# Prompt attention: where the next head's row-maximum products stand between the blocks of the current head

## The chip, the cores and the metric

The kernel runs on one core of a Trainium2 chip. The metric is the device time of one execution in microseconds (us). Before the change three executions took 2024.40, 2025.45 and 2025.91 us; the median is 2025.45. One more execution was profiled, and all rows below come from that one.

## The reference, cut to what matters

One step of a hybrid encoder layer is computed for a prompt of 2048 frames and for 32 new frames of a running stream. The change touches only the prompt's attention, with 8 heads of width 64:

```python
def _fox_attention(q, k, v, cq, ck, q_offset):
    ...
        logits = jnp.einsum('bqhd,bkhd->bhqk', qblk, k, preferred_element_type=jnp.float32) * scale
        logits = logits + cblk.swapaxes(1, 2)[..., None] - ck_t[:, :, None, :]
        mask = k_pos[None, :] <= pblk[:, None]
        logits = jnp.where(mask, logits, -jnp.inf)
        probs = jax.nn.softmax(logits, axis=-1)
        return jnp.einsum('bhqk,bkhd->bqhd', probs.astype(v.dtype), v)
```

The softmax needs the maximum of each row of logits. After attention come the output gate (silu of z_B), two projections, a merge and a layer norm.

## The kernel before, in words

A first stage (`front`) does the input norm and projections. A second (`rest`) does the prompt's attention, the sample's attention, the merge and the output norm, each with its own instruction list on every engine. The engines run in order and meet only through semaphores.

**Attention of one head.** The 2048 queries are four groups q of 512 columns, the keys 16 blocks kb of 128. Causality leaves 4q + 4 key blocks for group q, so a head has 40 iterations, numbered st = 0 to 39: st 0 to 3 are group 0, 4 to 11 group 1, 12 to 23 group 2, 24 to 39 group 3. The last four blocks of a group lie on the diagonal and have 512, 384, 256 and 128 columns. In iteration st TensorE does, in this order: `scores` of iteration st + 3 (two products, L1531 and L1532, and on the diagonal a mask product L1534), the units of this iteration (below), and `values` of iteration st (three products, L1546 to L1548, the high and low parts of the probabilities by the high and low parts of v). ScalarE takes the exponential twice (L1608 to `p`, L1609 to the rounded `p_hi`), VectorE forms `p_lo` by a subtraction (`low`, L1639). `values(st)` waits for `low(st)`. Four score banks and rings of four let this run ahead by three.

**Units.** The row maxima of a head are computed while the head before it runs. A unit (i, c) is one product of query block i with up to 512 keys (L1560; where it touches the diagonal a mask product L1563 is added), and VectorE reduces it to one column of maxima (`at_piece_max`, L1646). There are 40 units for a head, 24 of full width and 16 masked ones that are 128, 256, 384 or 512 wide. They use two banks in turn, so TensorE's unit u waits until VectorE has read unit u - 2. After unit 39 VectorE does `whole_max` (L1653, L1655, L1657); at iteration `TURN` TensorE transposes the result (L1568) once it is there, ScalarE copies it, and SyncE's queue puts it into the next head's operand. In iteration st VectorE does `low` of st + 1, then the iteration's units, then at some iterations `take` (L1665, a copy of an output bank) or `invert` (L1629, at st = 9). Units 0 to 39 go with heads 0 to 6; the last head has none. The maxima of head 0 itself are computed in the first stage.

**Finishing of the head before.** From the second head on, GpSimd scales (L1699) and gates (L1704) the previous head's output by quarters and forms its low part (L1708). ScalarE rounds a quarter (`upper`, L1592) behind the exponentials of iterations 23, 27, 31 and 35, and GpSimd's L1708 waits for it. The order on GpSimd is scale 0, gate 0, scale 1; low 0, gate 1, scale 2; low 1, gate 2, scale 3; low 2, gate 3; low 3. The first scale waits for a DMA that starts from `invert`.

**What sets where units stand** is `step_units(st)`: units st * 4 // 3 up to (st + 1) * 4 // 3, so the pattern 1, 1, 2 through iterations 0 to 29 and none in 30 to 39, wherever the blocks are wide or narrow.

Of the kernel before, what the change touches and what calls it, by code (L numbers as in the profile page):

```python
# [154 lines left out]
NU = len(UNITS)  # L155
# [1160 lines left out]
def rest(nc, held, s, g_out, lead, cache_k, cache_v, causal, blocks, wpa_tiles, wpb_tiles, w_out, ln_out, y_prompt, y_sample):  # L1316
    with ExitStack() as ctx:
        att = prompt_attention(nc, held, s, lead, causal)
        sam = sample_attention(nc, held, s, att, cache_k, cache_v, blocks)
        mrg = merge(nc, held, s, g_out, att, sam, wpa_tiles, wpb_tiles)  # L1320
# [37 lines left out]
def prompt_attention(nc, held, s, lead, causal):  # L1358
    st_ = Stage()
    with ExitStack() as ctx:  # L1360
# [24 lines left out]
        m_bank = [pb(f"m{i}") for i in range(2)]  # L1385
# [20 lines left out]
        steps = [(q, kb) for q in range(NQ) for kb in range(4 * q + 4)]  # L1406
# [3 lines left out]
        NU = len(units)  # L1410
        LEAD = 3

        def step_units(st):
            return range(min(NU, st * 4 // 3), min(NU, (st + 1) * 4 // 3))

        INVERT = 9
        FINISH = {20 + 4 * q + x + x // 2: (q, x) for x in range(3) for q in range(NQ)}
        FINISH_LOW = {st + 5: q for st, (q, x) in FINISH.items() if x == 0}
        TURN = 31

        def used(h, slots, per):
            return per * (h // slots + (1 if h % slots else 0))
# [93 lines left out]
        def tensor(pe):  # L1516
            def scores(h, b, st):
                q, kb = steps[st]
                d = max(0, kb - 4 * q)
                keys, cols = slice(kb * P, (kb + 1) * P), slice(d * P, QW)  # L1520
                asked = slice(q * QW + d * P, (q + 1) * QW)
                if st == 0:
                    if h == 1:
                        pe.wait_ge(ones_set, 6)
                    if h:
                        pe.wait_ge(main_in[b], used(h, 2, 96))
                        pe.wait_ge(m_in[h % 3], used(h, 3, 32))
                pe.wait_ge(p_done, NS * h + st + 1)
                bank = s_bank[st % RING]
                diagonal = kb >= 4 * q  # L1530
                pe.matmul(bank[:, cols], ks[:, b, keys], qs[:, b, asked], start=True, stop=False)  # L1531
                last = pe.matmul(bank[:, cols], km[h % 3][:, keys], qm[h % 3][:, asked], start=False, stop=not diagonal)  # L1532
                if diagonal:
                    last = pe.matmul(bank[:, d * P:(d + 1) * P], eye_b[:, :], mask_b[:, :], start=False, stop=True)  # L1534
                last.then_inc(s_done, 1)

            def values(h, b, st):
                q, kb = steps[st]
                d = max(0, kb - 4 * q)
                cols = slice(d * P, QW)  # L1540
                if kb == 0:
                    pe.wait_ge(o_read, NQ * h + q + 1)
                pe.wait_ge(lo_done, NS * h + st + 1)
                r = st % RING
                o = o_bank[q % 2][:, cols]
                pe.matmul(o, v_hi[:, b, kb, :], p_hi[:, r, cols], start=(kb == 0), stop=False)  # L1546
                pe.matmul(o, v_hi[:, b, kb, :], p_lo[:, r, cols], start=False, stop=False)  # L1547
                pe.matmul(o, v_lo[:, b, kb, :], p_hi[:, r, cols], start=False, stop=(kb == 4 * q + 3))\  # L1548
                  .then_inc(pv_done, 1)

            def unit(h, b, u, bank):
                i, c = units[u]
                end = min((c + 1) * QW, (i + 1) * P)
                width = end - c * QW
                if u == 0:
                    pe.wait_ge(max_in[h % 3], used(h, 3, 48))
                    if h > 1:
                        pe.wait_ge(rows_done, h - 1)
                pe.wait_ge(unit_read, NU * (h - 1) + u + 1)
                last = pe.matmul(bank[:, 0:width], qm[h % 3][0:HD + 2, i * P:(i + 1) * P], km[h % 3][0:HD + 2, c * QW:end],  # L1560
                                 start=True, stop=(c < i // 4))
                if c == i // 4:
                    last = pe.matmul(bank[:, width - P:width], mask_b[:, :], eye_b[:, :], start=False, stop=True)  # L1563
                last.then_inc(unit_done, 1)

            def turn(h):
                pe.wait_ge(split, h)
                pe.transpose(m_bank[0][0:2 * NB, 0:P], neg_max[:, :].bitcast(F32), eye[:, :]).then_inc(turned, 1)  # L1568

            def head(h, b, more=True, ahead=True):  # L1570
                for st in range(NS):
                    if st + LEAD < NS:
                        scores(h, b, st + LEAD)
                    elif ahead:
                        scores(h + 1, 1 - b, st + LEAD - NS)
                    if more:
                        for u in step_units(st):
                            unit(h + 1, 1 - b, u, m_bank[u % 2])
                        if st == TURN:
                            turn(h + 1)  # L1580
                    values(h, b, st)

            for st in range(LEAD):
                scores(0, 0, st)
            for h in range(H):
                head(h, h % 2, h < H - 1, h < H - 1)
# [9 lines left out]
        def scalar(act):  # L1596
# [5 lines left out]
            def probs(h, st):  # L1602
                q, kb = steps[st]
                cols = slice(max(0, kb - 4 * q) * P, QW)
                r = st % RING
                act.wait_ge(s_done, NS * h + st + 1)
                act.wait_ge(pv_done, NS * h + st + 1)
                act.activation(p[:, r, cols], s_bank[r][:, cols], ACT.Exp, scale=SCALE)  # L1608
                act.activation(p_hi[:, r, cols], s_bank[r][:, cols], ACT.Exp, scale=SCALE).then_inc(p_done, 1)  # L1609

            def copy_rows(h):
                act.wait_ge(turned, h)
                if h > 1:
                    act.wait_ge(m_in[(h - 1) % 3], used(h - 1, 3, 32))
                act.activation(neg_rows[:, :], m_bank[0][0:2 * NB, 0:P], ACT.Copy).then_inc(rows_done, 1)

            for h in range(H):
                for st in range(NS):
                    probs(h, st)
                    if h < H - 1 and st == TURN + 1:  # L1620
                        copy_rows(h + 1)
# [11 lines left out]
        def vector(dve, sam):  # L1633
# [33 lines left out]
            def head(h, b, more=True):  # L1667
                for st in range(NS):
                    if st + 1 < NS:
                        low(h, st + 1)  # L1670
                    elif more or not b:
                        low(h + 1, 0)
                    if more:
                        for u in step_units(st):
                            unit(h + 1, u, m_bank[u % 2])
                            if u == NU - 1:
                                whole_max(h + 1)
                    if st - 2 in ends[:-1]:
                        take(h, b, ends.index(st - 2))
                    if b and st == 1:  # L1680
                        take(h - 1, 1 - b, NQ - 1)
                    if st == INVERT and h:
                        invert(dve, h - 1)
                if b:
                    take(h, b, NQ - 1)
# [27 lines left out]
        def gpsimd(pool, sam):  # L1713
# [7 lines left out]
            for h in range(1, H):  # L1721
                for st in range(NS):
                    if st in FINISH_LOW:
                        lower(pool, h - 1, 1 - h % 2, FINISH_LOW[st])
                    if st in FINISH and FINISH[st][1] < 2:
                        (scale, gate)[FINISH[st][1]](pool, h - 1, 1 - h % 2, FINISH[st][0])

        st_.sync, st_.tensor, st_.scalar, st_.vector, st_.gpsimd = sync, tensor, scalar, vector, gpsimd
    return st_

# [820 lines left out]
```

## Time and profile before

| what | value |
|---|---|
| median of three executions | 2025.45 us |
| the profiled execution's own time | 2026.13 us |
| its span, first to last instruction | 2024.3 us |
| around the span | 1.8 us |
| TensorE, VectorE, ScalarE, GpSimd busy | 94%, 63%, 43%, 17% of the span |
| TensorE's mean granted clock | 0.985 |
| prompt attention | from 1121.5 to 1576 us of the span |

Busy shares are averages over stages with different limits. A row of a timeline gives the start, the duration, engine, line, operation and what was idle before it and why. TensorE's products overlap, so what one costs is the distance from its start to the next start, not its duration. VectorE's instructions overlap a little too: one of 0.68 us is followed 0.60 us after its start.

### The profile page before, as it was taken

To read this page: it belongs to the slowest core of one execution; us is meant where nothing else is said; L and a number is where in the kernel's file an instruction comes from. 1 tells how busy PE (TensorE), PEld (TensorE's weight loads), DVE (VectorE), ACT (ScalarE), POOL (GpSimd) and SP (SyncE) were. 2 spreads that over 40 slices of the span, in tenths; PEclk is the share of its full clock that TensorE was granted. 3 is DMA by queue.
4 is the path that set the end of the run, shared out by engine and by line. 5 is a ranking of instruction groups with operands and counts; after the bars stand their busy time and mean duration, and the time that the engine had idled before them with its cause. 6 is when DMAs were issued, how large, how long until landed. Compare 5 with 4: busy or idle time off the path is not lost. (4 is left out here: it accounts for less than half of the span.)

```text
span 2024.3 us, 28791 instructions
## 1 busy us (share of the span) xinstructions
PE 1897.1 (94%) x10726; PEld 1734.2 (86%) x10726; DVE 1266.9 (63%) x2067; ACT 866.9 (43%) x1546; POOL 352.5 (17%) x241
## 2 busy tenths in 40 slices
PE   2899999999999999999999699999999889999997
PEld 2899999999999999999989577777777789997885
DVE  7688888955455465454645588889997432234454
ACT  4354555534343343433323477676668700111111
POOL 4000101000010100000000202333324632332222
PEclk9999999999999999999999799999999899999999
DMA  5489888868878896879887625556554596664432
GB/s 178 170 293 326 285 300 307 292 224 299 292 284 292 281 300 206 300 245 308 258 267 240 136 43 106 112 126 126 121 100 134 178 362 235 216 190 132 147 125 81
DMA packets 272750, 435.99 MB, mean 215 GB/s; under 512 B 63236, under 2 KB 139156, under 8 KB 268476
## 3 DMA queue, kind: packets, MB, share of 16 engines
q1 hardware_dynamic: 272612, 434.16, 68.1%
q8 instruction: 86, 1.41, 0.3%
q14 instruction: 52, 0.43, 0.1%
HBM read 285.18 MB, written 148.78 MB: 214 GB/s over the span
## 5 line engine op out<-in xcount | busy, mean ns | idle before, releaser
L740 ACT ACTIVATE fr_wq<-fr_raw 128x512 fp32r<-128x512 f32 x288 | 177.9, 625 | 207.4 <-PE fr_d L607 135.4
L1639 DVE TENSOR_TENSOR at_p_lo<-at_p,at_p_hi 128x512 fp32r<-128x512 f32 (+1 forms) x320 | 229.3, 725 | 45.4 <-ACT at_p_hi L1609 44.9
L1608 ACT ACTIVATE at_p<-at_s 128x512 f32<-128x512 f32 (+1 forms) x320 | 170.5, 533 | 122.6 <-PE at_s L1532 75.1
L605 PE MATMUL fr_b<-fr_xh,fr_wq 128*128 128x348 f32 x576 | 189.8, 329 | 21.1 <-DVE fr_u L1151 14.6
L605 PE MATMUL fr_a<-fr_xh,fr_wq 128*128 128x348 f32 x576 | 187.7, 326 | 18.9 <-ACT fr_p L836 17.1
L991 DVE TENSOR_TENSOR fr_wq<-fr_raw,fr_wq 128x512 fp32r<-128x512 f32 x288 | 192.8, 684 | 9.9 <-ACT fr_wq L740 6.2
L605 PE MATMUL fr_c<-fr_xh,fr_wq 128*128 128x348 f32 x576 | 187.2, 325 | 2.3 <-DMA fr_wq<-w_mixed 2.3
L606 PE MATMUL fr_a<-fr_xl,fr_wq 128*128 128x348 f32 x576 | 187.0, 325 | 0.0
L607 PE MATMUL fr_b<-fr_xh,fr_wq 128*128 128x348 f32 x576 | 186.8, 324 | 0.0
L606 PE MATMUL fr_b<-fr_xl,fr_wq 128*128 128x348 f32 x576 | 186.6, 324 | 0.0
L607 PE MATMUL fr_a<-fr_xh,fr_wq 128*128 128x348 f32 x576 | 186.4, 324 | 0.0
L606 PE MATMUL fr_c<-fr_xl,fr_wq 128*128 128x348 f32 x576 | 185.6, 322 | 0.0
L607 PE MATMUL fr_c<-fr_xh,fr_wq 128*128 128x348 f32 x576 | 185.2, 322 | 0.0
L1646 DVE TENSOR_REDUCE at_piece_max<-at_m 128x1 f32<-128x512 f32 (+2 forms) x280 | 162.8, 601 | 22.1 <-PE at_m L1563 16.5
L1609 ACT ACTIVATE at_p_hi<-at_s 128x512 fp32r<-128x512 f32 (+1 forms) x320 | 169.5, 530 | 0.0
L1145 DVE TENSOR_TENSOR fr_res<-fr_c,fr_u 128x348 f32<-128x348 f32 x72 | 37.4, 519 | 184.2 <-PE fr_c L607 184.1
L1546 PE MATMUL at_o<-at_p_hi,at_main 128*128 128x512 f32 (+1 forms) x320 | 131.1, 410 | 3.8 <-DVE at_p_lo L1639 3.8
L605 PEld LDWEIGHTS fr_b<-fr_xh,fr_wq 128*128 128x128 f32 x576 | 109.7, 190 | 25.6 <-issue 17.9
L605 PEld LDWEIGHTS fr_a<-fr_xh,fr_wq 128*128 128x128 f32 x576 | 109.3, 190 | 19.5 <-issue 19.5
L1531 PE MATMUL at_s<-at_main 128*128 128x512 f32 (+1 forms) x320 | 118.3, 370 | 8.0 <-ACTq L1597 8.0
L1560 PE MATMUL at_m<-at_km,at_qm 66*128 66x512 f32 (+2 forms) x280 | 104.8, 400 | 17.8 <-DVE at_piece_max L1646 8.9
L1532 PE MATMUL at_s<-at_qm,at_km 68*128 68x512 f32 (+1 forms) x320 | 117.9, 369 | 0.0
(315 smaller groups left out, 4697.5 us busy)
## 6 DMA issues: line engine op xcount, KB each, us to landing
fr_wq<-w_mixed SPq DMA_DIRECT2D x192, 512.0 KB, 5.4
fr_raw<-w_tiles SPq DMA_DIRECT2D x96, 512.0 KB, 5.5
w_mixed<-fr_wq SPq DMA_DIRECT2D x96, 512.0 KB, 4.6
mg_gates<-merge_gates SPq DMA_DIRECT2D x40, 416.0 KB, 3.9
fr_raw<-w_tiles SPq DMA_DIRECT2D x48, 256.0 KB, 5.2
merge_gates<-fr_res SPq DMA_DIRECT2D x32, 348.0 KB, 6.8
mixed<-mg_mixed SPq DMA_DIRECT2D x40, 208.0 KB
ln_h<-h_rows SPq DMA_DIRECT2D x16, 512.0 KB, 5.6
```

Source lines behind the costliest of these rows:

```text
L605: pe.matmul(to, wh[:, idx, k, :], xh[:, idx, k, :], start=first, stop=False, skip_group_check=skip)
L606: pe.matmul(to, wh[:, idx, k, :], xl[:, idx, k, :], start=False, stop=False, skip_group_check=skip)
L607: last = pe.matmul(to, wl[:, idx, k, :], xh[:, idx, k, :], start=False, stop=end, skip_group_check=skip)
L740: act.activation(wh[:, idx], operand(i, idx), ACT.Copy).then_inc(w_hi[idx], 1)
L991: dve.tensor_tensor(wl[:, idx], operand(i, idx), wh[:, idx].bitcast(F32), ALU.subtract).then_inc(w_lo[idx], 1)
L1531: pe.matmul(bank[:, cols], ks[:, b, keys], qs[:, b, asked], start=True, stop=False)
L1532: last = pe.matmul(bank[:, cols], km[h % 3][:, keys], qm[h % 3][:, asked], start=False, stop=not diagonal)
L1546: pe.matmul(o, v_hi[:, b, kb, :], p_hi[:, r, cols], start=(kb == 0), stop=False)
L1608: act.activation(p[:, r, cols], s_bank[r][:, cols], ACT.Exp, scale=SCALE)
L1609: act.activation(p_hi[:, r, cols], s_bank[r][:, cols], ACT.Exp, scale=SCALE).then_inc(p_done, 1)
L1639: dve.tensor_tensor(p_lo[:, r, cols], p[:, r, cols], p_hi[:, r, cols].bitcast(F32), ALU.subtract)\
L1646: dve.tensor_reduce(piece_max[:, i, c:c + 1], bank[:, 0:width], AX_X, ALU.max)\
```

## The change

The number of units of an iteration now depends on its block: one for the blocks up to and with the first diagonal one (512 wide), two beside the 384 and 256 wide blocks, three beside the 128 wide one. The third of three is issued on TensorE after `values`, the first two before it, as before. That makes 8, 12 and 16 units for groups 0, 1 and 2, and the last four units stand in iterations 24 to 27; iterations 28 to 39 have none. `TURN` goes from iteration 31 to 30. VectorE's list takes the same `step_units`; its code is otherwise unchanged. Nothing is added or removed.

```diff
+        beside = [1 + (kb > 4 * q) + (kb == 4 * q + 3) for q, kb in steps]
+
         def step_units(st):
-            return range(min(NU, st * 4 // 3), min(NU, (st + 1) * 4 // 3))
+            return range(min(NU, sum(beside[:st])), min(NU, sum(beside[:st + 1])))
...
-        TURN = 31
+        TURN = 30
...
                     if more:
-                        for u in step_units(st):
+                        for u in step_units(st)[:2]:
                             unit(h + 1, 1 - b, u, m_bank[u % 2])
                         if st == TURN:
                             turn(h + 1)
                     values(h, b, st)
+                    if more:
+                        for u in step_units(st)[2:]:
+                            unit(h + 1, 1 - b, u, m_bank[u % 2])
```

## Rows read from the trace of the kernel before

**Rows 1.** Two stretches: length; busy PE, PEld, DVE, ACT, POOL; clock; DMA share, GB/s.
```profile
1135.00:1188.00 53.00, 53.00 (x268) 41.51 (x267) 44.79 (x87) 36.71 (x78) 0.00 (x0) 0.98 0.40 77
...
1245.10:1302.30 57.20, 54.99 (x275) 41.66 (x274) 51.75 (x88) 39.32 (x86) 17.19 (x12) 1.00 0.54 112
```

**Rows 2.** Waits of TensorE in 1245 to 1302: total us, times, longest.
```profile
PEld at_m L1560 <- DVE at_piece_max L1646: 4.0, 6, 0.9
```

**Rows 3.** Waits of TensorE in 1135 to 1188, the first head.
```profile
PEld at_m L1560 <- DVE at_piece_max L1646: 0.6, 3, 0.3
```

**Rows 4.** Timeline of GpSimd, 1206 to 1232.
```profile
1208.67 1.29 POOL L1699 TENSOR_TENSOR at_y<-at_y,at_rcp_all 64x512 f32<-64x512 f32 x1 [76.09 <-DMA at_rcp_all<-rcps]
...
1218.33 1.28 POOL L1708 TENSOR_TENSOR at_y_lo<-at_y,at_y_hi 64x512 fp32r<-64x512 f32 x1 [5.00 <-ACT at_y_hi L1592]
```

**Rows 5.** Timeline of VectorE, 1208 to 1232.
```profile
1209.00 1.50 DVE L1639 TENSOR_TENSOR at_p_lo<-at_p,at_p_hi 128x512 fp32r<-128x512 f32 x1
1210.43 0.54 DVE L1646 TENSOR_REDUCE at_piece_max<-at_m 128x1 f32<-128x384 f32 x1
...
1217.40 0.54 DVE L1639 TENSOR_TENSOR at_p_lo<-at_p,at_p_hi 128x384 fp32r<-128x384 f32 x1
...
1218.67 1.23 DVE L1639 TENSOR_TENSOR at_p_lo<-at_p,at_p_hi 128x256 fp32r<-128x256 f32 x1
```

**Rows 6.** Timeline of all engines, 1245 to 1251.
```profile
1246.89 0.23 PE L1563 MATMUL at_m<-at_eye_b,at_mask_b 128*128 128x128 bf16 x1
...
1247.16 0.42 DVE L1646 TENSOR_REDUCE at_piece_max<-at_m 128x1 f32<-128x256 f32 x1 [0.20 <-PE at_m L1563]
...
1247.51 0.28 DVE L1639 TENSOR_TENSOR at_p_lo<-at_p,at_p_hi 128x128 fp32r<-128x128 f32 x1
...
1248.22 0.48 PE L1560 MATMUL at_m<-at_km,at_qm 66*128 66x512 f32 x1
...
1248.59 0.36 PE L1546 MATMUL at_o<-at_p_hi,at_main 128*128 128x256 f32 x1
...
1249.02 0.40 PE L1531 MATMUL at_s<-at_main 128*128 128x512 f32 x1
...
1249.52 0.68 DVE L1639 TENSOR_TENSOR at_p_lo<-at_p,at_p_hi 128x512 fp32r<-128x512 f32 x1
...
1249.73 0.22 PE L1546 MATMUL at_o<-at_p_hi,at_main 128*128 128x128 f32 x1
...
1250.01 0.45 PE L1531 MATMUL at_s<-at_main 128*128 128x512 f32 x1
...
1250.12 0.68 DVE L1646 TENSOR_REDUCE at_piece_max<-at_m 128x1 f32<-128x512 f32 x1
```

**Rows 7.** Timelines of VectorE, GpSimd and TensorE around the transposition, 1231.8 to 1241.
```profile
1234.09 1.02 DVE L1655 TENSOR_SCALAR at_neg_max<-at_row_max 128x16 fp32r<-128x16 f32 x1
...
1233.79 1.28 POOL L1704 TENSOR_TENSOR at_y<-at_y,at_zb 64x512 f32<-64x512 f32 x1
...
1235.37 0.28 PE L1568 MATMUL at_m<-at_eye,at_neg_max 128*32 128x128 f32 x1 [0.25 <-DVE at_neg_max L1657]
...
1235.97 0.50 PE L1546 MATMUL at_o<-at_p_hi,at_main 128*128 128x512 f32 x1 [0.32 <-DVE at_p_lo L1639]
```

**Rows 8.** Timeline of TensorE, 1206 to 1232: start, us, instruction.
```profile
1212.86 0.50 PE L1560 MATMUL at_m<-at_km,at_qm 66*128 66x512 f32 x1 [0.51 <-DVE at_piece_max L1646]
...
1216.86 0.22 PE L1531 MATMUL at_s<-at_main 128*128 128x128 f32 x1
...
1230.20 0.40 PE L1531 MATMUL at_s<-at_main 128*128 128x512 f32 x1
...
1231.60 0.39 PE L1531 MATMUL at_s<-at_main 128*128 128x512 f32 x1
```

**Rows 9.** Timelines of VectorE and of GpSimd from 1258 and 1259.
```profile
1259.05 0.24 DVE L1629 RECIPROCAL at_rcp<-at_sums 128x16 f32<-128x16 f32 x1
...
1265.93 1.29 POOL L1699 TENSOR_TENSOR at_y<-at_y,at_rcp_all 64x512 f32<-64x512 f32 x1 [25.22 <-DMA at_rcp_all<-rcps]
```

## The prediction

> **What bounds the kernel now.** I read the stretches of attention first. A whole head in the middle takes 57.2 us, and TensorE is busy in 55.0 of them; the first head, from where it runs freely, fills 53.0 of 53.0 [rows 1]. TensorE issues the same products for both, so its stream alone is about 53 us, and what the later heads have beyond it is waiting. The waits name it: in the later head TensorE's weight loads wait six times for VectorE's read of a maximum bank, 4.0 us in all; in the first head three times, 0.6 us [rows 2, 3]. What differs is GpSimd, which works 17.2 us in a later head and not at all in the first [rows 1]. So the change can win at most the waiting of six heads, 6 x 4.2 = 25 us, and what the first head waits. It can't make TensorE's stream shorter.
>
> The timelines then say how GpSimd comes in. It starts L1699 at 1208.67 for 1.29 us; VectorE's L1639, begun at 1209.00, takes 1.50 us instead of 0.68 and ends 0.54 behind GpSimd's end [rows 4 to 6]. The reduction right after it takes its usual 0.54 at 384 columns (as the L1639 of 384 does, 1217.40) [rows 5]. So the two engines take turns with two-input work; reductions are not held. The arithmetic on the maxima is held too: L1655 has 16 columns and takes 1.02 us, from 1234.09 to the end of GpSimd's L1704 (1233.79 + 1.28 = 1235.07), and the transposition and the next `values` start late behind it [rows 7].
>
> The Trainium skill ("GPSIMD Engine Reference", Key points) says that GpSimd shares its SBUF interfaces with VectorE, against its instructions with two SBUF inputs or in a 2-port mode. The trace agrees: L1639 and L1655 are held, L1646, which reads one PSUM bank, is not. By this rule moving units cannot change how much VectorE is held, only when, and the forecast below takes it so.
>
> **The prices.** An iteration with full blocks and one unit is 1231.60 - 1230.20 = 1.40 us on TensorE [rows 8]. Two scores and a full unit are 1249.73 - 1249.02 = 0.71, so a full unit is 0.24; the three `values` of 128 columns are 1250.01 - 1249.73 = 0.28; a masked unit costs 0.37 at 512 columns (1248.59 - 1248.22), of which 0.12 is the mask and the slower start behind it; masked `values` of 256 columns are 1249.02 - 1248.59 = 0.43, so 0.35 without it [rows 6]. A second unit right behind an unmasked one costs about 0.31 (an estimate: 0.24 and the 0.07 slower start). On VectorE a 512 wide `low` or reduction is followed 0.60 later (1249.52 to 1250.12), a 256 wide one 0.35 later (1247.16 to 1247.51) [rows 6]; 0.20 and 0.47 for 128 and 384 follow from 0.28 and 0.54 less the same 0.08 [rows 5, 6]. The mask of a unit starts 0.27 before its reduction (1246.89, 1247.16) [rows 6]; for an unmasked full one I take 0.45 from its start.
>
> The 40 units, their masks, reductions and waits are all there as before. No DMA is added, and SyncE's list has the same order.
>
> **Where the units go.** On full blocks 4/3 units cost VectorE 0.60 + 0.80 = 1.40 per iteration against TensorE's 1.40 + 0.08 = 1.48: no reserve. With one it is 1.20 against 1.40, which gives 0.2 back per iteration, and `low` may be 1.3 late before `values` waits (2.8 us from a unit's iteration to the `values` two later, less 1.5 of VectorE's own work). On the diagonal it is the reverse. Take group 1, iterations 8 to 11, units 12 to 19 plus unit 20 in iteration 12, all of it on VectorE: 0.47 + 0.60; 0.35 + 0.60 + 0.20 and `invert` 0.16; 0.20 + 1.20; 0.60 + 0.35 + 0.60 + 0.60. In iterations 10 and 11 that is 3.55 us, and TensorE has 1.28 (scores 0.47, units 0.24 + 0.24 or 0.31, values 0.35) and 1.45 (0.47, 0.16 for a masked 256, 0.31, values 0.28, third unit 0.24) = 2.73. Only two banks lie between. Counted from iteration 10's start at 0: units 15 and 16 are issued at 0.47 and 0.78, read until 1.60 and 2.20; unit 18 could be issued at 1.99 and waits 0.27 for the read of 16; `values` follows, and unit 19 could go 0.59 after 18 and waits 0.35 for the read of unit 17, which stands behind `low(12)` and ends at 3.14. So group 1 costs 0.6 us that was not there. Group 0 goes the same way with smaller units: unit 6 waits 0.34 and unit 7 0.21, so 0.55.
>
> Group 2 meets GpSimd. Its first three instructions (burst A) start 6.9 us behind `invert` (1259.05 to 1265.93 in the second later head) [rows 9]. `invert` comes 0.9 later than before, so A begins at iteration 14.5, just after iteration 13's extra `take`, and stretches `low(15)`, `low(16)` and `low(17)`. I get `values` waits of 0.5, 0.2 and 0.1, some 1.05 us with their slower starts. Before, A cost 1.2 (the wait at 1212.86 and what stands around it [rows 8]): the reserve of one-unit iterations is eaten by the backlog. Burst B starts 1.47 after the scores of block 23 (1216.86 to 1218.33) [rows 4, 8], that is in iteration 21. There VectorE begins `low(22)` 1.31 after the same scores (unit 28 issued at 0.22, ready at 0.67, read until 1.31), 0.16 before GpSimd. Then `low(23)` and `low(24)` are held, 0.9 and 0.3, with 2, 2 and 3 units around them: units 32, 33, 34 wait 0.1, 0.07 and 0.3, and unit 35, issued after `values(23)`, waits 0.8 for the read of 33. B costs 1.4, before 1.3 with five units. Burst C falls on iterations 25 to 29: `low(28)` is held 0.6, and `whole_max`, now in iteration 27, meets scale 3 as it met gate 2 before; TensorE doesn't stop at the transposition, two iterations away, but `values(29)` waits 0.85. With burst D 0.25 more, C and D cost 1.15 against 2.1 before (units 1.0, transposition and `values` 1.1, [rows 7]).
>
> The sum for a later head: 0.55 + 0.6 + 1.05 + 1.4 + 1.15 = 4.75 against 4.2 + 0.4 = 4.6 before (0.4: my reading of the first head's own waits out of the 0.6 of [rows 3]). That is +0.15 to +0.2, six times, +1.1. The first head has no GpSimd work: 0.55 + 0.6 + 0.6 for its three groups, less the 0.4 that goes, +1.35. Together +2.5 us, or 2028.6 for an execution like the profiled one (2026.13: span 2024.3 and 1.8 around it). The profiled one was 0.7 over the median, so 2028.
>
> The bounds of what no row shows, the waits of the new order: none at all would be -4.6 x 6 - 0.4 = -28; every burst as dear as the dearest now (2.1 for C and D) and the diagonals as above is 3 x 2.1 + 1.15 = 7.45 per head, +17 and +1.4. The value comes from the walk above, which goes by the nearest rows.
>
> The Trainium skill ("VectorE: DVE Perf Modes", The DRAIN you can't avoid) has the next VectorE instruction wait until the one before has left the pipe, which reads as no overlap: 0.68 from start to start. The rows have 0.60 [rows 6], so the measurement decides. By the rule iterations 10 and 11, with seven such instructions, would cost 0.5 more per diagonal, some +10 us over 7 heads, 2038.
>
> **The rivals.**
> 1. Exchange, as summed: 2028, own range 2024 to 2033. Chance 0.47.
> 2. Faster: the one-unit iterations keep their reserve. For it speaks 1.20 against 1.40, and that A now meets one unit where it met two; against it the backlog of iterations 11 to 13. If A costs 0.3 instead of 1.05 and B's third unit finds its bank read (0.8 less), a head is 1.55 shorter than in my sum: 2028 - 6 x 1.55 = 2019. Chance 0.2.
> 3. Slower: in iteration 21 GpSimd is first. The place is `low(22)`, the margin 0.16 us; behind GpSimd it ends 1.2 later, units 29 to 32 queue behind it, and TensorE waits 0.7 more in units 31 and 32. It decides from the point where unit 28 is read later than 1.47 after the scores of block 23. 2028 + 6 x 0.7 = 2032; if it also loses `low(27)` (a tie in my walk), another 0.5 a head, 2035. Chance 0.27.
> 4. It does nothing: TensorE is 96% busy in a head and the waits only move, heads stay at 57.2: 2025.5. Chance 0.06.
>
> **How the numbers follow.** 0.2% is 4 us, about what a measurement of this kernel can tell from no change. Faster (under 2021.4) holds nearly all of rival 2: 0.18. Slower (over 2029.5) holds rival 3 and the upper quarter of the first: 0.34. Same holds the rest, 0.48. The range is 2018 to 2035: it takes in rivals 2 and 3 and leaves their ends out.
>
> **What would show it.** The period of a middle head, 57.2 now, is 57.3 to 57.5. The first head is longer by 1.3. TensorE waits for `at_piece_max` in iterations 3 and 11 in every head, the first too, where it doesn't now; the dearest is the third unit of iteration 23. The wait at the transposition is gone, one at `values` of iteration 29 is there. L1655 stays near 1 us or is half that. If iterations 3 and 11 show no wait, the two-bank argument is wrong and the kernel is faster; if the `low` of iteration 21 takes over 1 us, rival 3 holds.

## The result: slower by 0.8%, forecast slower by 0.1%

The changed kernel took 2039.86 us (median of 5; 2038.05 to 2047.28) against 2025.91 us of the kernel before beside it (median of 5; 2024.40 to 2028.36): a ratio of 1.0078, 95% interval 1.0056 to 1.0100. The forecast was 2028, range 2018 to 2035. The sign of the likeliest case was right, its size was not, and the time lies over the range.

The page of the profile after, its first lines:

```profile
span 2038.0 us, 28791 instructions
...
PE 1912.4 (94%) x10726; PEld 1746.6 (86%) x10726; DVE 1265.1 (62%) x2067; ACT 867.2 (43%) x1546; POOL 358.4 (18%) x241
```

As many instructions as before, in 13.7 us more. Two heads of it, as stretches (columns as in [rows 1]):

```profile
1251.20:1308.90 57.70, 55.37 (x276) 42.25 (x275) 50.83 (x88) 39.50 (x87) 18.86 (x12) 1.00 0.52 111
1366.60:1427.10 60.50, 58.28 (x275) 44.52 (x275) 51.93 (x88) 39.65 (x87) 17.83 (x12) 0.94 0.51 106
```

The first answers to the 57.20 of [rows 1]; the second was 56.4 long in the profile before and is 60.5 here, at a granted clock of 0.94. The length of every head, from the start of one head's fourth `scores` to the next one's (worked out from the start times of that product in the two traces):

```
head               0      1      2      3      4      5      6
before         63.72  57.20  57.27  56.87  56.40  57.23  57.26
after          65.30  59.03  57.68  57.77  60.50  58.69  59.11
half speed (us)    -    3.4      -      -    6.8    3.4    3.4   at iterations 23, 24
```

The last row is how long TensorE's clock was granted at 1.2 instead of 2.4 GHz around those iterations; before there was no such stretch in heads 1 to 7. The 13.7 us of the two profiled executions come apart so: 2.7 stand before attention, in code that the change doesn't touch; 1.6 in head 0; 4.0 are what six heads would take at the 57.7 of the two without a fall (6 x (57.7 - 57.04), the mean before); 6.5 are what heads 1, 4, 5 and 6 take beyond that; the rest of the kernel is 1.1 shorter.

The 2.7 us go with the clock too: between 62 and 1110 us it was granted at 1.2 GHz for 20.5 us in this execution and for 10.2 us in the one before. Over all 18 profiled kernels of this case, whose code is the same there, it was 6.8 to 27.3 us, and the fourth `scores` of head 0 start at 1122.3 and 1122.5 us in the two with 6.8 and at 1131.4 in the one with 27.3. So whether a fall comes at a given place differs from execution to execution, and one profile alone says little about one head.

**What the trace confirms.** TensorE in head 2, iteration 3 (timeline: start, us, instruction):

```profile
1255.92 0.23 PE L1565 MATMUL at_m<-at_eye_b,at_mask_b 128*128 128x128 bf16 x1
1256.28 0.50 PE L1562 MATMUL at_m<-at_km,at_qm 66*128 66x512 f32 x1
...
1256.79 0.28 PE L1550 MATMUL at_o<-at_p_hi,at_main 128*128 128x128 f32 x1
1257.08 0.38 PE L1562 MATMUL at_m<-at_km,at_qm 66*128 66x256 f32 x1
```

(L1562 is the unit, L1565 its mask; L1548 to L1550 are `values`, L1644 is `low`, L1651 the reduction, L1660 the small instruction on the maxima, L1597 and L1620 are ScalarE's `upper` and copy.) A mask is followed 0.04 later where nothing waits; unit 6 comes 0.36 after it, so it waited 0.32. Unit 7 comes 0.29 after the last `values`, and 0.06 would do: 0.23. Forecast were 0.34 and 0.21. Iteration 11 takes 2.21 us in every head; the waits in it are 0.31 and 0.36, forecast 0.27 and 0.35.

**What it doesn't.** Around iteration 24 of head 4, in stretches of 7 us:

```profile
1396.00:1403.00 7.00, 6.03 (x29) 4.23 (x27) 7.00 (x12) 4.24 (x10) 3.94 (x3) 1.00 1.08 206
1403.00:1410.00 7.00, 6.84 (x19) 5.26 (x20) 5.18 (x9) 2.78 (x6) 2.39 (x2) 0.52 1.20 223
```

In the first, VectorE works without a gap (7.00 of 7.00), TensorE is held up for 1 us of 7; in the second its clock is 0.52 of full speed, and it gets 19 products done where it had 29. The full speed comes back at 1410.1, just behind that stretch: `scores` are 0.43 apart at 1407.41 and 0.23 at 1410.29.

```profile
1407.41 0.63 PE L1533 MATMUL at_s<-at_main 128*128 128x512 f32 x1
1407.84 0.63 PE L1534 MATMUL at_s<-at_qm,at_km 68*128 68x512 f32 x1
...
1410.29 0.40 PE L1534 MATMUL at_s<-at_qm,at_km 68*128 68x512 f32 x1
1410.52 0.39 PE L1562 MATMUL at_m<-at_km,at_qm 66*128 66x512 f32 x1
```

The same head shows the third rival. GpSimd begins L1713 at 1397.85, VectorE's `low(22)` comes at 1397.91 and takes 1.51 us:

```profile
1397.85 1.28 POOL L1713 TENSOR_TENSOR at_y_lo<-at_y,at_y_hi 64x512 fp32r<-64x512 f32 x1 [2.88 <-ACT at_y_hi L1597]
...
1397.91 1.51 DVE L1644 TENSOR_TENSOR at_p_lo<-at_p,at_p_hi 128x256 fp32r<-128x256 f32 x1
```

In head 2 the two started at the same time, 1282.46, and there it was GpSimd that waited (1.56 instead of 1.28):

```profile
1282.46 1.56 POOL L1713 TENSOR_TENSOR at_y_lo<-at_y,at_y_hi 64x512 fp32r<-64x512 f32 x1 [4.14 <-ACT at_y_hi L1597]
...
1282.46 0.41 DVE L1644 TENSOR_TENSOR at_p_lo<-at_p,at_p_hi 128x256 fp32r<-128x256 f32 x1
```

GpSimd's first three instructions of a head (burst A) went the other way: they cost less than forecast. VectorE's `low(15)` to `low(17)` of head 2 take 1.18, 1.17 and 1.17 us; the three held ones of the same burst in the kernel before take 1.57, 1.30 and 1.16. GpSimd's first instruction waits instead, 2.13 us where it took 1.29 [rows 9]. The kernel before, then the one after:

```profile
1266.20 1.57 DVE L1639 TENSOR_TENSOR at_p_lo<-at_p,at_p_hi 128x512 fp32r<-128x512 f32 x1
```

```profile
1272.80 2.13 POOL L1704 TENSOR_TENSOR at_y<-at_y,at_rcp_all 64x512 f32<-64x512 f32 x1 [25.95 <-DMA at_rcp_all<-rcps]
...
1274.31 1.18 DVE L1644 TENSOR_TENSOR at_p_lo<-at_p,at_p_hi 128x512 fp32r<-128x512 f32 x1
```

Iterations 16 to 19 take 5.77 us there and 5.57 in head 0, which has no GpSimd work: 0.2 us, where 1.05 was forecast.

And two waits of `values`, 0.65 us at iteration 32 and 0.4 at 33 in each later head (some 1.2 us with their slower starts), were forecast as 0.25. ScalarE there, in head 2:

```profile
1295.04 0.59 ACT L1614 ACTIVATE at_p_hi<-at_s 128x512 fp32r<-128x512 f32 x1
1297.77 0.27 ACT L1620 ACTIVATE at_neg_rows<-at_m 32x128 f32<-32x128 f32 x1 [2.14 <-PE at_m L1570]
1297.94 0.62 ACT L1597 ACTIVATE at_y_hi<-at_y 64x512 fp32r<-64x512 f32 x1
1298.46 0.57 ACT L1613 ACTIVATE at_p<-at_s 128x512 f32<-128x512 f32 x1
```

Exponential 31 is done at 1295.63; then ScalarE stands 2.14 us at its copy of the maxima, which waits for the transposition, then does `upper` of quarter 2, and only then exponential 32.

### The profile page after: what moved, and what is told of

Its sections match the earlier page's. It is cut to its first block and busy times, and to the rows that moved or that the text cites. A ratio compares the mean times of both kernels' runs of the same rounds, so it can differ in the third digit from the quotient of the medians.

```text
span 2038.0 us, 28791 instructions
## 1 busy us (share of the span) xinstructions
PE 1912.4 (94%) x10726; PEld 1746.6 (86%) x10726; DVE 1265.1 (62%) x2067; ACT 867.2 (43%) x1546; POOL 358.4 (18%) x241
## 5 line engine op out<-in xcount | busy, mean ns | idle before, releaser
L1644 DVE TENSOR_TENSOR at_p_lo<-at_p,at_p_hi 128x512 fp32r<-128x512 f32 (+1 forms) x320 | 227.6, 724 | 52.5 <-ACT at_p_hi L1614 51.7
L605 PE MATMUL fr_b<-fr_xh,fr_wq 128*128 128x348 f32 x576 | 190.9, 331 | 20.7 <-DVE fr_u L1151 14.8
L1651 DVE TENSOR_REDUCE at_piece_max<-at_m 128x1 f32<-128x512 f32 (+2 forms) x280 | 163.7, 604 | 29.5 <-PE at_m L1565 15.9
L1548 PE MATMUL at_o<-at_p_hi,at_main 128*128 128x512 f32 (+1 forms) x320 | 131.1, 410 | 7.9 <-DVE at_p_lo L1644 7.9
L1562 PE MATMUL at_m<-at_km,at_qm 66*128 66x512 f32 (+2 forms) x280 | 110.0, 411 | 15.4 <-DMA at_km<-forget_rows 7.5
```

Source lines behind the costliest of these rows:

```text
L605: pe.matmul(to, wh[:, idx, k, :], xh[:, idx, k, :], start=first, stop=False, skip_group_check=skip)
L1644: dve.tensor_tensor(p_lo[:, r, cols], p[:, r, cols], p_hi[:, r, cols].bitcast(F32), ALU.subtract)\
L1651: dve.tensor_reduce(piece_max[:, i, c:c + 1], bank[:, 0:width], AX_X, ALU.max)\
```

## The experiments

Each ran beside the kernel before on the same chip; ratios are to that, with 95% intervals. Executions of one kernel spread by some 10 us here, so beside the median the length of the heads 1 to 6 is given. Where the clock doesn't fall they lie within 0.9 us of each other at worst (56.40 to 57.27 before) and within 0.01 at best (free_before). Each kernel has one profile, so a head's clock is known from six heads of one execution.

**Parts of the change.** Four kernels: the transposition alone, group 2 alone, groups 0 and 1 alone, and all three units ahead of `values`.

```diff
turn30       -        TURN = 31                                  (of the kernel before)
             +        TURN = 30
group2       +        beside = [(1 + (kb > 4 * q) + (kb == 4 * q + 3)) if q == 2
             +                  else (st + 1) * 4 // 3 - st * 4 // 3 for st, (q, kb) in enumerate(steps)]   (TURN 31)
group01      +        beside = [(1 + (kb > 4 * q) + (kb == 4 * q + 3)) if q < 2 else 1 if q == 2
             +                  else (st + 1) * 4 // 3 - st * 4 // 3 for st, (q, kb) in enumerate(steps)]   (TURN 31)
third_first  -                        for u in step_units(st)[:2]:       (of the changed kernel)
             +                        for u in step_units(st)[:3]:
```

> The kernel before with the transposition at iteration 30 instead of 31, units where they were. Theory (waits for the two banks on the diagonal, GpSimd's holds around iteration 23, and the half-speed clock behind them): this part does nothing, TensorE already waits for the maxima at iteration 31, so it waits the same time one iteration earlier; 2024 to 2028 us, head periods 57.2 +- 0.3, one half-speed stretch inside attention at most. Rival (the earlier transposition is what costs): 2030 or more, with a wait of TensorE for at_neg_max of over 1.5 us a head.

Measured: 2030.92 us, ratio 1.0020 (1.0004 to 1.0037). Heads 57.3 to 57.9, 0.6 more than before on average, and no fall of the clock in them; iterations 30 to 33 take 6.7 us instead of 5.9. The expectation of no cost was wrong, and the rival's mechanism isn't there either (TensorE's own wait for L1657 is 0.5 us). The waits of ScalarE name it:

```profile
ACT at_neg_rows L1615 <- PE at_m L1568: 2.9, 1, 2.9
```

With the copy one exponential earlier, it and `upper` both stand behind exponential 31, and `values` 32 and 33 wait 1.0 us as in the changed kernel.

> The kernel before, with only group 2's 16 units (iterations 12 to 23) placed by width, 1 each and 2, 2, 3 at the end. Theory: this is where GpSimd holds VectorE, so most of the loss comes back: TensorE waits at iterations 22 to 24 for some 2 us, the clock falls to half in several heads, 2032 to 2040 us, mean granted clock under 0.983. Rival (what costs is the number of units beside narrow blocks in every group alike, the clock is chance): one of three groups, so a third of the 14 us, 2030 us.

Measured: 2035.49 us, 1.0048 (1.0033 to 1.0062), as expected. The half-speed stretches are there, at iterations 23 and 24 of four heads (6.8, 6.8, 3.4, 3.4 us). A head with one and one without:

```profile
1246.60:1305.80 59.20, 57.34 (x276) 44.17 (x274) 51.12 (x88) 39.38 (x86) 17.27 (x12) 0.94 0.52 108
1480.30:1536.80 56.50, 54.50 (x275) 41.77 (x274) 51.05 (x88) 39.22 (x86) 18.16 (x12) 1.00 0.46 94
```

Without a fall it is shorter than before (57.20, [rows 1]): by placement alone group 2 gains 0.3 to 0.7 us, and the clock takes it back.

> The other part: groups 0 and 1 placed by width (8 and 12 units), group 2 one unit for each iteration, and the last 8 as before. Theory: iterations 3 and 11 cost 1.2 us a head (8 us in all), but group 2 has 12 units instead of 16 where GpSimd holds VectorE, which gives back about 1 us in six heads: 2026 to 2031 us, no half-speed stretch at iterations 24 and 25. Rival (diagonals alike): two thirds of the 14 us, 2035 us.

Measured: 2030.76 us, 1.0013 (0.9996 to 1.0030), within what was expected. Iterations 3 and 11 take 1.97 and 2.21 us as in the changed kernel, and iterations 12 to 25 now run almost without a wait; but the two-unit iteration 26 meets the third burst, TensorE waits 1.27 us at its second unit, and the clock falls at iteration 27 in three heads. "No half-speed stretch at iterations 24 and 25" held only because the place moved.

> The changed kernel with all three units of a 128 wide block ahead of values instead of two ahead and one behind. Theory: the third unit waits 0.3 us longer at the bank (the 0.28 us of values no longer stand before it), and values are late by that, in three places of a head: 3 to 6 us over the changed kernel, 2043 to 2046 us. Rival (placing a unit behind values is what costs): 2035 us or less.

Measured: median 2053.16 us of four executions (2038.17, three of 2053), 1.0103 (1.0062 to 1.0145): 13 over the changed kernel, more than the 3 to 6 expected. Iterations 3 and 11 take 2.33 and 2.50 instead of 1.97 and 2.21, 0.3 to 0.4 each as expected, iteration 23 3.15 to 3.3 instead of 2.94 (3.72 in head 2, where the clock falls inside it); putting the third unit behind `values` is a help. That the slower three had more falls of the clock is likely by their granted clock (0.974 to 0.977 against 0.982), not shown by a trace.

**The order on ScalarE.**

```diff
turn31  -        TURN = 30                                       (of the changed kernel)
        +        TURN = 31
copy32  -                    if h < H - 1 and st == TURN + 1:      (of the changed kernel, TURN 30)
        +                    if h < H - 1 and st == TURN + 2:
```

> The changed kernel with the transposition back at iteration 31. Theory (at 30, ScalarE's copy of the maxima and its rounding of quarter 2 fall behind the same exponential, 31, so exponential 32 is late and values 32 and 33 wait 1.0 us a head): those two waits go, another of up to 0.5 us at iteration 31 may come; heads without a half-speed stretch take 57.0 +- 0.3 instead of 57.7, the whole is 3 to 5 us under the changed kernel. Rival (GpSimd's hold alone makes values 32 and 33 late): the waits at 32 and 33 stay, same time as the changed kernel.

> The changed kernel (transposition at 30) with ScalarE's copy of the maxima one exponential later, behind number 32 and so behind the rounding of quarter 2. Theory (at 31 both stand behind exponential 31, and exponential 32 waits for the transposition and for both): the waits of values 32 and 33, 1.0 us together, go; heads without a fall of the clock take 56.9 +- 0.2 us as with the transposition at 31. Rival (the place of the transposition on TensorE matters, or GpSimd's hold at 32): 57.7 us stays.

Measured: turn31 2034.29 us, 1.0043 (1.0025 to 1.0061); copy32 2036.40 us, 1.0056 (1.0036 to 1.0076). Heads without a fall take 56.9 us in both, 0.75 less than with the change as it was; the wait at iteration 33 is gone, that at 32 is down from 0.65 to 0.3, not gone as expected. So it is the place of the copy among the exponentials and not the place of the transposition on TensorE. Both still have three falls, at iterations 23 and 24, and heads of 58.2 to 59.7.

**GpSimd's holds taken away.** In `scale`, `gate` and `lower` the slices are 8 columns wide, and `y_store` sends `y_hi` twice, so that most of the scaling and gating and the low part are left out:

```diff
-            pool.tensor_tensor(at, at, rcp_all[:, q * QW:(q + 1) * QW], ALU.mult).then_inc(y_scaled, 1)
+            pool.tensor_tensor(at[:, 0:8], at[:, 0:8], rcp_all[:, q * QW:q * QW + 8], ALU.mult).then_inc(y_scaled, 1)
```

> The kernel before with GpSimd's scale, gate and low part cut to 8 of 512 columns (and the rounded part stored in place of the low part), so that part of the output gate is left out. Theory (GpSimd's holds make nearly all of TensorE's waits): the middle heads take 53.0 to 53.5 us like the first one, 2001 to 2005 us, no half-speed stretch inside attention after the start. Rival (ScalarE's rounding or VectorE's own load makes the waits): heads over 55 us.

> The changed kernel with the same cut. Theory: the waits in iterations 3 and 11 (1.2 us) and at the third unit of iteration 23 (0.6 us) stay, since the two banks make them and not GpSimd; the rest goes, and with it the falls of the clock: middle heads 54.5 to 55.2 us, each 1.4 to 1.8 over free_before, 10 to 13 us over it in all. Rival (the bank waits only matter together with GpSimd): within 3 us of free_before. Second rival (the clock falls by the bank waits alone): half-speed stretches at iterations 24 and 25 in some heads, over 15 us above free_before.

Measured: free_before 1993.44 us, 0.9837 (0.9813 to 0.9860); free_after 2009.80, 0.9915 (0.9888 to 0.9942). A middle head of each:

```profile
1245.00:1297.93 52.93, 52.93 (x275) 41.59 (x274) 46.26 (x89) 39.19 (x86) 3.03 (x12) 1.00 0.58 121
```
```profile
1252.00:1307.40 55.40, 54.34 (x276) 42.16 (x275) 46.85 (x89) 39.34 (x86) 4.36 (x12) 1.00 0.54 116
```

Without holds TensorE is busy all through the even pattern's head (52.93 of 52.93); its weight loads still wait 0.6 us for banks, but behind products that are running. Placing by width costs 2.46 us a head, in the main 1.2 of waiting at iterations 3 and 11, 0.9 at 22 and 23 and 0.4 at iteration 32. The theory had 1.4 to 1.8: its places were right, but it had 0.6 at iterations 22 and 23 and nothing at 32. (free_before is 8 us under its range, since the end of the kernel, behind attention, is 8.1 us shorter too.) Six heads of 2.46 are 14.8 us, the medians differ by 16.4. No clock falls in heads 1 to 6 of either. So three units beside a narrow block cost by themselves, as the two-bank argument says, and GpSimd is not needed for it; the second rival, falls by the bank waits alone, did not show in any of the six heads.

**One or two units, never three.**

```diff
early2  +        beside = [1, 2, 2, 2, 2, 1, 2, 1, 2, 1, 2, 2] + [1] * 20 + [0] * 8      (TURN 33)
```

> A version meant to beat both: 20 units in iterations 0 to 11 (1 or 2 each, never three: 1 2 2 2, 2 1 2 1 2 1 2 2), then one in each of iterations 12 to 31, none after; transposition at 33. Theory: with one unit an iteration, VectorE's reserve of 0.2 us an iteration takes up GpSimd's holds, the bank waits before iteration 12 stay under 0.4 us: middle heads 54.5 to 55.5 us, 2012 to 2018 us, clock falls rarer. Rival (what a hold costs does not depend on how many units stand beside it): 57 us a head, 2026 us.

Measured: 2027.60 us, 0.9997 (0.9982 to 1.0011), heads of 56.6 instead of the 54.5 to 55.5 hoped for. The bank waits went as expected; what TensorE waits for now is `low`:

```profile
PEld at_o L1548 <- DVE at_p_lo L1644: 3.7, 9, 0.9
...
PEld at_m L1562 <- DVE at_piece_max L1651: 0.8, 3, 0.3
```

The reserve of 0.2 us an iteration takes up the first burst (iteration 18 takes 1.60 us instead of 1.40), but not the later ones, which come through to `values` with up to 0.9 us. The rival was nearer. No clock falls: the nine waits lie apart.

**Shorter holds.** The same work of GpSimd in two or four instructions.

```diff
-            pool.tensor_tensor(at, at, rcp_all[:, q * QW:(q + 1) * QW], ALU.mult).then_inc(y_scaled, 1)
+            for x in range(PARTS):
+                c = slice(x * QW // PARTS, (x + 1) * QW // PARTS)
+                last = pool.tensor_tensor(at[:, c], at[:, c], rcp_all[:, q * QW + c.start:q * QW + c.stop], ALU.mult)
+            last.then_inc(y_scaled, 1)
```

(`gate` and `lower` likewise; `PARTS` is in the name, what stands behind it is the kernel it was put into.)

> The kernel before with each of GpSimd's finishing operations issued as four of 128 columns instead of one of 512, the same work in all. Theory (a subtraction of VectorE waits for the rest of one GpSimd instruction, up to 1.25 us): it then waits 0.4 us at most, TensorE's waits of 4.3 us a head (57.2 against 52.9 without GpSimd's work) fall by more than half, middle heads 54 to 55.5 us, 2010 to 2018 us. Rival (what counts is how long GpSimd works, and four pieces take longer): heads of 57 us or more, 2026 us or more.

> The same in two pieces of 256 columns. Theory: a wait of at most 0.7 us, middle heads between those of one and of four pieces, 55 to 56.5 us, 2014 to 2022 us. Rival: no difference from the kernel before, 57 us a head.

> The changed kernel with GpSimd's operations in four pieces. Theory: the waits for the two banks stay (55.4 us a head without GpSimd's work), the holds add less than 1 us, and as the waits no longer add up around iteration 23 the clock does not fall there: middle heads 55.8 to 56.8 us, no half-speed stretch at iterations 23 and 24, 2018 to 2026 us, 10 us over split4_before. Rival (the clock falls for another reason): half-speed stretches at iteration 23 or 24 in some heads, as in the changed kernel.

> The version with at most two units an iteration (20 in iterations 0 to 11, one each in 12 to 31) and GpSimd's operations in four pieces. Theory: its waits are all for values behind a held subtraction (2.8 us a head) but 0.5 us for banks; they fall by more than half: middle heads 54.2 to 55.2 us, 2008 to 2016 us, level with split4_before within 3 us. Rival: 56.6 us a head as before the split.

Measured: split4_before 2033.53 us, 1.0034 (1.0017 to 1.0051); split2_before 2011.71, 0.9939 (0.9916 to 0.9962); split4_after 2045.57, 1.0101 (1.0064 to 1.0138); split4_early2 2032.52, 1.0044 (1.0026 to 1.0062). In two pieces it does more than was expected (heads of 55 to 56.5, 2014 to 2022 us): heads of 54.4 to 55.0 us, and the bank waits of [rows 2] are down from 4.0 to

```profile
PEld at_m L1561 <- DVE at_piece_max L1647: 1.5, 5, 0.5
```

In four pieces they are 1.4, but one 512 column operation now takes 2.25 us instead of 1.29 (1267.33, below), GpSimd is late with gate 3, and ScalarE, in order, stands before `upper` of quarter 3 with exponential 36 behind it:

```profile
1267.33 2.25 POOL L1702 TENSOR_TENSOR at_y<-at_y,at_rcp_all 64x128 f32<-64x128 f32 x4 [25.00 <-DMA at_rcp_all<-rcps]
...
1296.76 0.63 ACT L1593 ACTIVATE at_y_hi<-at_y 64x512 fp32r<-64x512 f32 x1 [1.95 <-POOL at_y L1710]
```

`values(36)` waits 1.9 us, and the clock falls at iterations 36 and 37 in four of six heads, which take 57.3 us; the two others take 55.8. All three kernels in four pieces missed their ranges. split4_after's heads take 58.0 to 58.1 us, expected were 55.8 to 56.8: ScalarE waits 1.5 us for gate 3 there too, and weight loads of `values` 29, 32 and 36 wait 1.0, 0.9 and 1.3 us for `low`. As expected it has no fall at iterations 23 and 24, nor anywhere in heads 1 to 6. split4_early2's heads take 56.4 to 57.4, expected were 54.2 to 55.2; its waits now stand at `values` 32 and 33 (1.4 to 1.7 and 0.8), with a fall at iteration 33 in two heads. So a third mechanism, not named ahead: GpSimd itself became late.

**Two pieces in the other placements.**

> The changed kernel with GpSimd's operations in two pieces. Theory: bank waits stay (55.4 us a head without GpSimd's work), holds of at most 0.7 us add 0.7 to 1.2; no fall of the clock at iteration 23 or 24; heads 56.0 to 56.7 us against 54.9 of split2_before, 8 to 12 us over it, 2019 to 2024 us. Rival (the falls do not hang on the holds): half-speed stretches at 23 or 24 in some heads.

> The same with the transposition at 31. Theory: 0.5 to 0.8 us a head less than with it at 30, heads 55.4 to 56.0 us: by width still loses to the even pattern once the holds are small, since then only its bank waits are left; 4 to 7 us over split2_before. Rival (by width wins once holds and ScalarE's order are mended): 54.9 us or less a head.

> At most two units an iteration, one each in iterations 12 to 31, and GpSimd's operations in two pieces. Theory: bank waits 0.4 us a head, holds of at most 0.7 us against a reserve of 0.2 us an iteration: heads 54.2 to 55.0 us, level with split2_before or up to 4 us better, 2008 to 2012 us. Rival (it loses where values wait directly for a subtraction, as in early2): 55.5 us or more a head.

Measured:

```
                median us   ratio (95%)                  heads 1 to 6    half speed in them
split2_before     2011.71   0.9939 (0.9916 to 0.9962)    54.4 to 55.0    none
split2_early2     2009.65   0.9935 (0.9908 to 0.9962)    54.5 to 54.6    none
split2_turn31     2027.61   1.0016 (1.0002 to 1.0031)    56.4 to 57.1    none
split2_after      2032.52   1.0040 (1.0024 to 1.0056)    56.9 to 57.0    none
```

split2_after is 0.2 us a head and 8 us in all over what was expected (its profiled execution is the one that starts attention at 1131.4), split2_turn31 0.4 to 1 a head and 9 us; its `values(29)` still wait 0.84. But with shorter holds the falls of the clock are gone while the bank waits stay. With free_after, where the holds are gone, this says that at iterations 23 and 24 the falls came only where holds and bank waits stood together. They are not tied to these two causes: in split4_before one wait of 1.9 us had a fall behind it. Placing by width is still 1.6 to 2.1 us a head behind the even pattern. Two versions beat both kernels, by 0.6%: the kernel before with GpSimd's work in two pieces, and the one or two unit version with it. They ran on different chips, and which is faster isn't settled.

## Why the prediction was wrong, step by step

Two steps failed that the total shows: the clock, taken at full speed throughout (point 7), and the earlier transposition, taken as free (point 6). Two more terms were off: point 1 made the forecast 2 us too low, point 4 made it 5 us too high.

1. *TensorE's stream is 53 us a head and the rest is waiting.* Right: 52.93 in free_before. But the waits before were summed as 4.2 + 0.4 = 4.6, and a head of 57.20 is only 4.27 over 52.93. The 0.4, the first head's own waits, cost nothing: free_before has the same 0.6 of them. This made the forecast 0.33 a head, 2 us in all, too low.
2. *GpSimd and VectorE take turns with two-input work, reductions are free.* Right: it carried every later result, and halving GpSimd's pieces cut the waits. The Trainium skill's rule on the shared interfaces ("GPSIMD Engine Reference", Key points) agreed with each trace read for it. What I drew from it, that moving units "cannot change how much VectorE is held, only when", was wrong: where VectorE is first, GpSimd waits, as at 1272.80 and 1282.46 above.
3. *Diagonals, 0.55 and 0.6 us.* Right within a tenth in every head (waits of 0.32 + 0.23 and 0.31 + 0.36). The first head, whose group 2 is in it too, became 65.30 - 63.72 = 1.58 longer, forecast 1.35.
4. *Burst A, 1.05 us.* Measured 0.2 in heads 1, 2, 4, 5 and 6 and 0.5 in head 3. This is half of rival 2: the one-unit iterations did keep their reserve. Its other half, that burst B's third unit finds its bank read, did not come: it waited 0.78.
5. *Burst B, 1.4 us, with `low(22)` 0.16 ahead of GpSimd.* Near, about 1.6 by my prices, where VectorE was first, but the margin was 0.00, not 0.16: my walk had VectorE's backlog 0.15 too small. Head 4 lost the race, and iterations 22 and 23 took 1.2 us longer than in head 2 (the last 1.4 us of them at half speed already), forecast 0.7. Rival 3 was true for one head of six; I had let it hold for all or none.
6. *Bursts C and D, 1.15 us.* The wait at `values(29)` (0.85) came at 0.71. D failed: forecast 0.25, measured 1.0, 1.2 with the slower starts. The step was "TensorE doesn't stop at the transposition, two iterations away". I followed the transposition on TensorE and what it waits for; I didn't put ScalarE's copy into its order, where `TURN + 1` = 31 is also the place of `upper` for quarter 2. turn30, turn31 and copy32 show it: 0.6 to 0.8 us a head, 4 to 5 us in all.
7. *The clock.* The sum took every product at full speed, and no term or rival had a fall. In the profiled execution the half-speed stretches together with head 4's lost race are 6.5 us, the largest term. The rows of before gave a hint that I passed over: the first head had a granted clock of 0.98 [rows 1], being at half speed until 1137.35, and ahead of that, from 1108 to 1117 us, TensorE was busy 5.49 of 9.00 us. And the change drew waits from iterations 16 to 31 together into 22 to 24. turn31 gives the price of a fall, net of the waits that grow shorter behind it: its heads 3 and 6 take 58.27 and 58.95 beside 56.95, so 1.3 us for 3.4 at half speed and 2.0 for 6.8; its head 4, which lost the race of point 5 as well, takes 59.73.
8. *The rule on the DRAIN*. Read as no overlap, what the Trainium skill says ("VectorE: DVE Perf Modes", The DRAIN you can't avoid) would have given 2038, near the result, but for a reason that isn't there: in the timeline after, VectorE's instructions of 0.68 are still 0.60 apart. I had read only half of it; the same section adds that an instruction that isn't held starts earlier.

```profile
1279.40 0.68 DVE L1644 TENSOR_TENSOR at_p_lo<-at_p,at_p_hi 128x512 fp32r<-128x512 f32 x1
1280.00 0.68 DVE L1651 TENSOR_REDUCE at_piece_max<-at_m 128x1 f32<-128x512 f32 x1
1280.60 0.68 DVE L1644 TENSOR_TENSOR at_p_lo<-at_p,at_p_hi 128x512 fp32r<-128x512 f32 x1
```

So a head without a fall takes 57.7 us, 4.75 over 52.93, which is the sum of the prediction to the hundredth. That was luck: A was 0.85 too dear, D 0.9 too cheap. Two slips of arithmetic changed nothing: iteration 10 adds up to 1.30 us on TensorE (and takes 1.30), not 1.28, and rival 3 with a quarter of rival 1 is 0.39, not 0.34.

Of the 14 us of the medians, then, in the profiled pair: 1.6 for the first head, near the forecast, about 4.6 for the place of the copy (6 x (57.70 - 56.93)), about -0.7 for the placement itself in the later heads (6 x (56.93 - 57.04)), 6.5 for the falls and the lost race, 2.7 ahead of attention, which go with 10 us more at half speed there, and -1.1 behind it. Why a fall comes in head 1 and not in head 2, whose waits at iteration 23 are the same, is open; no run here varies that alone.

## What to carry to other kernels

Units of work that need two engines belong beside work that leaves the *slower* of the two free; a narrow block is short on TensorE, but the reduction beside it is not, and with two banks the third unit in a row waits until the first is read. When a step is moved, write down its place in the order of every engine it touches, the copy behind the transposition too. Waits that are harmless when scattered can cost more when drawn together, because TensorE's clock may fall behind them. And where two engines exclude each other, try shorter instructions: halving GpSimd's gained 0.6% here, more than any placement of the units alone, while quartering them made GpSimd late and lost 0.3%.

## What the hardware showed that I had not expected

- Six kernels with TensorE waits drawn together at iterations 22 to 27 (the changed one, group2, group01, third_first, turn31, copy32) had 3.4 or 6.8 us at 1.2 GHz behind them in three or four of six heads; the kernels with the same holds and scattered waits (before, turn30, early2) and those with short or no holds had none there. Two of the latter had falls elsewhere, behind waits of 1.4 us and more (split4_before at iterations 36 and 37, split4_early2 at 33).
- GpSimd's `scale` of 64 x 512 takes 1.29 us in one instruction and 2.25 in four (VectorE's turns between them included): splitting in four costs it up to a quarter us for each piece. Where VectorE doesn't come between, pieces of 128 columns start 0.42 us apart (split4_after), so four take 1.7 us and the split alone costs 0.4.
